# Banded-value projection jobs moved from the causal attention stage to the end of the projections, rotation matmul one job later

## The diff under test

The four jobs `bv` become the last four of the projection jobs. They are no longer issued in the causal stage; VectorE copies them out in the projections. The rotation matmul of a job is issued one step later than before, and within its step ahead of the group-mean matmul. The order of the weight units in the stream is as before.

```diff
-JOBS += [(nm, i) for nm in ("ak", "aq", "bk", "bq", "cq") for i in range(4)]
+JOBS += [(nm, i) for nm in ("ak", "aq", "bk", "bq", "cq", "bv") for i in range(4)]
-TOKEN_MAJOR = ("av",)
+TOKEN_MAJOR = ("av", "bv")
...
+                if step - 3 in RP:
+                    key = ("rt", t, step - 3)
+                    q.wait_ge(*vacant(key, b := nb.take()))
+                    q.wait_ge(*released(("pj", t, step - 3)))
+                    e.matmul(ps[b][:, :], C(CM_ROT), qn[:, RP.index(step - 3) % 2, :],
+                             start=True, stop=True).then_inc(*filled(key))
                 if step - 1 in FM:
                     key = ("hs", t, step - 1)
                     q.wait_ge(*vacant(key, b := nb.take()))
                     q.wait_ge(*at("hsq", t, step - 1))
                     e.matmul(ps[b][:, :], C(JOB_CM[JOBS[step - 1][0]]), sqh[:, FM.index(step - 1) % 2, :],
                              start=True, stop=True).then_inc(*filled(key))
-                if step - 2 in RP:
-                    key = ("rt", t, step - 2)
-                    q.wait_ge(*vacant(key, b := nb.take()))
-                    q.wait_ge(*released(("pj", t, step - 2)))
-                    e.matmul(ps[b][:, :], C(CM_ROT), qn[:, RP.index(step - 2) % 2, :],
-                             start=True, stop=True).then_inc(*filled(key))
...
-                for _ in range(bv_plan(t, j)):
-                    next(beside_scores)
...
-                q.wait_ge(*released(("bv", t, 3)))
+                q.wait_ge(*released(("pj", t, JOB["bv", 3])))
...
         def projections(t):
             for step in range(len(JOBS) + 2):
+                if 1 <= step <= len(JOBS) and JOBS[step - 1][0] == "bv":
+                    key = ("pj", t, step - 1)
+                    q.wait_ge(*full(key))
+                    e.tensor_copy(out=job_dst(t, *JOBS[step - 1]),
+                                  in_=bank_of(key)[:, :].rearrange("p (a c) -> p a c", c=64)).then_inc(*release(key))
...
-                    if j + 1 == min(9, 4 * t + 3):
-                        key = ("bv", t, h)
-                        q.wait_ge(*full(key))
-                        e.tensor_copy(out=job_dst(t, "bv", h),
-                                      in_=bank_of(key)[:, :].rearrange("p (a c) -> p a c", c=64)).then_inc(*release(key))
```

More of the change, by code:

```diff
@@ L578, in build_program @@
     NORM_GAIN = (PV_FFN1, PV_MIX, PV_FFN2, PV_FIN)
-    def bv_plan(t, j):
-        over = min(9, 4 * t + 3)
-        return 8 * (j + 1) // over - 8 * j // over if j < over else 0
     def b_blocks(t):
@@ L830, in a_tail @@
             yield
[L832 to L844, removed]
         def attention_a(t, tails, nb, side):
-            beside_scores = banded_values(t)
             nkb = 4 * t + 4
@@ L1232, in projections @@
                                in_=bank_of(key)[:, :].rearrange("p (a c) -> p a c", c=128)).then_inc(*release(key))
-                    else:
+                    elif step in FM:
                         m = FM.index(step)
```

## What the kernel has to compute

```python
x = x + 0.5 * swiglu(rmsnorm(x, ffn1_norm), ffn1_wg, ffn1_wu, ffn1_wd)
h = rmsnorm(x, mix_norm)
aq, ak, av, bq, bk, bv, cq = split(h @ w_in)             # 512 columns each
aq, ak = rope(rmsnorm(aq)), rope(rmsnorm(ak))            # per head of 64
o_a = diff_attention(aq, ak, av, lam)                    # block-causal: softmax(0) - lam * softmax(1)
o_b = chunk_band_attention(rmsnorm(bq), rmsnorm(bk), bv) # own chunk of 64 and eight before
o_c = memory_attention(rmsnorm(cq), mk, mv)              # 256 memory tokens
y = sum_n sigmoid(h @ w_gate_n + b_n) * (o_n @ w_branch_n)
x = x + y @ w_out
x = x + 0.5 * swiglu(rmsnorm(x, ffn2_norm), ffn2_wg, ffn2_wu, ffn2_wd)
out = rmsnorm(x, final_norm)                             # sequence 4096, width 1024, inner 2816
```

## Baseline

| what | value |
|---|---|
| median of the runs | 4056.42 us (4055.08 to 4060.56) |
| profiled execution, time / span of its slowest core | 4049.74 / 4048.2 us |
| TensorE / ScalarE / VectorE busy | 92% / 52% / 43% |
| causal score matmuls L882: idle before them, put down to the gain product L1468 | 25.5 us in 8 waits |
| group-mean matmul L811, rotation matmul L817 | 0.38 us each |
| square L1237, logarithm L1106, exponential L1108 (ScalarE) | 0.60, 0.68, 0.63 us |
| gain product L1468 (VectorE) | 0.75 us |
| one causal exponential L1267, 128x1024 | 0.97 us; four in a row 3.79 us |
| two successive score blocks with value matmuls between, second head of tile 3 | 1692.90 to 1695.55 us |
| copy of banded values out of PSUM, L1535 (VectorE), 128x512 | 0.69 us |

### Its profile

The page is one execution under the profiler, slowest core; times in us unless marked ns, Lnnn a source line. Parts: engine busy times, 40 slices in busy tenths (PEclk is TensorE's granted clock), DMA queues, the critical chain, the costliest instruction groups (busy, mean ns, idle before and its releaser), DMA issues.

```text
span 4048.2 us, 66818 instructions; the slowest of 8 cores (4012.6 to 4048.2 us)
## 1 busy us (share of the span) xinstructions
PE 3726.4 (92%) x23164; PEld 1925.4 (48%) x23164; DVE 1745.5 (43%) x2982; ACT 2109.9 (52%) x3200; POOL 171.1 (4%) x250
## 2 busy tenths in 40 slices
PE   7768989889998999989999899998999989999898
PEld 3434534454444545445445454454544545455553
DVE  3255433553335533454343543425434255332353
ACT  4253533634457343754448554495544964448833
POOL 0010001000010000100000000000000000000000
PEclk9989999899999999999999999999999999999999
DMA  9846998278961788227761356302463014541043
GB/s 174 146 85 122 166 186 180 63 149 171 216 153 40 184 195 207 81 74 189 214 195 37 98 176 221 136 25 84 150 204 139 17 59 168 183 157 35 25 141 120
DMA packets 106467, 543.09 MB, mean 134 GB/s; under 512 B 10784, under 2 KB 12064, under 8 KB 70048
## 3 DMA queue, kind: packets, MB, share of 16 engines
q1 hardware_dynamic: 79936, 375.00, 27.3%
q0 software_dynamic: 26208, 163.82, 24.4%
HBM read 632.33 MB, written 70.25 MB: 174 GB/s over the span
## 4 chain that ended last, share of the span: by engine, by line
PE 77%; ACT 7%; DMA 6%; DVE 5%; issue 5%; ACTq 0%; DVEq 0%; SPq 0%; POOL 0%; POOLq 0%
PE psall L742 26%; PE psall L762 14%; PE psall L866 7%; PE psall L882 4%; PE psall L910 4%; PE psall L1034 4%; PE psall L1049 3%; DMA wring<-wall 3%; PE psall L1058 2%; PE psall L723 2%; ACT ftmp L1106 2%; PE psall L798 2%; PE psall L839 2%; ACT ftmp L1108 1%; PE psall L801 1%
## 5 line engine op out<-in xcount | busy, mean ns | idle before, releaser
L742 PE MATMUL psall<-hT,wring 128*128 128x512 bf16 x5248 | 1144.2, 380 | 25.4 <-DMA wring<-scr 22.3
L742 PEld LDWEIGHTS psall<-hT,wring 128*128 128x128 bf16 x5248 | 514.5, 98 | 650.1 <-issue 37.2
L762 PE MATMUL psall<-U,wring 128*128 128x512 bf16 (+1 forms) x3344 | 634.0, 347 | 15.7 <-DMA wring<-wall 15.7
L1426 DVE TENSOR_TENSOR ftmp<-ftmp,psall 128x512 f32<-128x512 f32 x352 | 242.3, 688 | 667.9 <-ACT ftmp L1199 667.9
L762 PEld LDWEIGHTS psall<-U,wring 128*128 128x128 bf16 x3344 | 328.1, 98 | 295.4 <-issue 18.7
L1194 ACT ACTIVATE ftmp<-psall 128x512 f32<-128x512 f32 x352 | 209.9, 596 | 470.1 <-PE psall L742 439.1
L1267 ACT ACTIVATE U<-psall 128x1024 bf16<-128x1024 f32 (+3 forms) x322 | 294.2, 972 | 47.6 <-PE psall L882 31.9
L801 PE MATMUL psall<-hT,wring 128*128 128x512 bf16 x1280 | 300.9, 379 | 1.9 <-DVE bkT L1468 1.9
L1440 DVE SCALAR_TENSOR_TENSOR x_sb<-psall,x_sb 128x512 f32<-128x512 f32 (+1 forms) x152 | 92.3, 607 | 485.5 <-PE psall L762 485.5
L1146 ACT ACTIVATE U<-x_sb 128x512 bf16<-128x512 f32 x104 | 65.5, 629 | 436.4 <-DVE x_sb L1440 422.5
L910 PE MATMUL psall<-hT,wring 128*128 128x512 bf16 x768 | 233.4, 406 | 49.8 <-ACT ftmp L1292 48.6
(11 more groups left out here) (146 smaller groups left out, 4201.3 us busy)
## 6 DMA issues: line engine op xcount, KB each, us to landing
wring<-scr SPq DMA_DIRECT2D x159, 1024.0 KB, 6.4
wring<-wall POOLq DMA_DIRECT2D x91, 1024.0 KB, 12.9
wring<-scr SPq DMA_DIRECT2D x78, 704.0 KB, 4.4
wring<-scr SPq DMA_DIRECT2D x57, 768.0 KB, 4.1
wring<-wall POOLq DMA_DIRECT2D x50, 704.0 KB, 8.4
scr<-wring SPq DMA_DIRECT2D x31, 1024.0 KB, 11.6
wring<-wall POOLq DMA_DIRECT2D x39, 768.0 KB, 7.6
x_sb<-xT SPq DMA_DIRECT2D x32, 512.0 KB, 11.6
```

Source lines behind the costliest of these rows:

```text
L742: mm = e.matmul(ps[b][:, :], Wv(i, ((2 * (fc % 2) + part) * 8 + kc) * 128, 128), hT[:, kc, :], start=(kc == 0), stop=(kc == 7))
L762: mm = e.matmul(ps[b][:, cols], Wv(i, fc * 128, 128), hid(fc)[:, cols], start=(fc == 0), stop=(fc == NFC - 1))
L1426: e.tensor_tensor(out=sg, in0=sg, in1=bank_of(kg)[:, :], op=ALU.mult).then_inc(*release(kg))
```

## A guess before measuring

TensorE, 92% busy, was taken to bound the kernel; per tile 2.8 + 1.3 - 2.0 - 5.2 = -3.1 us, over eight tiles -25 us. That gave 4031 us, range 4010 to 4055 us.

## Measured

Change in run time: +0.39%.

| | before | after |
|---|---|---|
| ratio after / before, 95% interval | | **1.0039** [1.0026, 1.0052], some 16 us slower |
| undisturbed executions | 4053 to 4061 us | 4067 to 4076 us |
| profiled execution, span of its slowest core | 4048.2 us | 4065.3 us |
| mean span of the eight cores in it | 4027.1 us | 4052.0 us |

The medians over all ten executions (4056.9 and 4182.7 us) can't be compared: in several of them one die ran at a lower clock, in the kernel after more often, and the ratio leaves those out.

The account below looks back on a forecast made before the run.

Parts of the forecast that it names:

- first score later: Start of the causal stage: four value jobs add 6.9 us, the 4.55 us wait goes; first score 2.8 us later.
- steps with a rotation matmul: Projections: mean matmul waits for gain product's bank; six steps, less a gain at the first, lose 1.3 us a tile.
- first head: Causal stage's start: score blocks of 1.95 us at clock 0.50 speed up, 2.0 us back; eight matmuls less, 1.3 us.
- the three other heads: Causal stage: without eight value matmuls (1.73 us) each head comes down to the exponentials' pace, 1.3 us shorter.
- this ring: Projections: loop of mean matmul, logarithm, exponential and gain product, some 2.85 us with hand-overs, against steps of 2.55 us.
- The strongest case that I had put against the forecast: Causal stage paced by ScalarE: 0.7 us a head gained, mean-matmul loop costs 3 us a tile, 4064 us; slower had 0.11.

## Looking back

### Why the prediction was wrong

The prediction was 4031 us, 25 us faster, with a range of 4010 to 4055 us; measured was 0.39% (16 us) slower. Its four terms beside what the two traces show, per tile, as means of the eight cores over tiles 2 to 7:

| term | predicted | measured |
|---|---|---|
| first score later: four value jobs in, the wait behind the last query job out | +2.8 us | +2.87 us |
| steps with a rotation matmul | +1.3 us | +2.6 us |
| first head: full clock, eight matmuls less | -3.3 us | -3.35 us |
| the three other heads: eight matmuls less each | -3.9 us | +0.4 us |
| sum | -3.1 us | +2.6 us |

**The main cause of the slower kernel is the rotation matmul, ahead of the mean matmul and a job later.** Moved alone in the kernel before, it took the kernel to 1.0044 [1.0027, 1.006]; put back in the change, it brought the kernel to 0.9988 [0.9977, 0.9999]. The eight PSUM banks are handed out in one fixed order, and each of the three groups of a step (job, mean matmul, rotation) takes the next one. The last of the three always meets the bank of the job two steps back. Before, that was the rotation, which waited for that job's gain product anyway. In the new order it is the mean matmul, which had no need of it. Mean matmul, logarithm, exponential and gain product then form a ring that goes from job to job, 2.98 us round in place of a step of 2.52 us. With banks of their own for mean and rotation matmuls, and the rotation left as late as it was, the kernel took 0.9931 [0.9914, 0.9948] of before: the banks, not the delay, cost the time. The Trainium skill says in "Perfetto Trace Analysis", Optimizing Tensor Performance, that independent matmul groups should rotate through different banks so that emptying one overlaps the next group; this case agrees (twenty jobs in 42.1 us with banks by kind of group, in 47.0 us with the change's order), and adds that which group meets which old tenant decides it.

**The step of the rotation was right in its mechanism and too small.** The prediction named this ring, at 2.85 us for six steps less a gain at the first ones, 1.3 us a tile. The ring took 2.98 us, the hand-overs being longer than I had put them, and it set the pace of some eight steps, not six. The first ten jobs lost 1.2 us a tile, the second ten 1.4 us. This term alone was 10 us short over eight tiles; with the right size the forecast would have been about 15 us faster, still the wrong side.

**The step that failed was the other heads**, "without eight value matmuls (1.73 us) the head comes down to the exponentials' pace", put at 1.3 us a head. The value matmuls were also what kept TensorE busy while a head's weighted sums are postponed. Without them it stood still for 0.40 to 0.52 us between scores (before, 0.18 to 0.20 us, at a clock of 1.00), its granted clock fell to 0.71 over the 5 us around them, and the postponed sums ran at the lower level: in tile 3 such a head took 17.18 us, before 16.32 us. Of the 120 heads (second to fourth, tiles 3 to 7, eight cores) 74 lost some 1.5 us that way. With unread matmuls put into these gaps the 15 heads of a core took 346.3 us in all, against 359.9 us with the change and 356.6 us before. So the clock took 13.6 us; and without that loss a head gives back 0.7 us, not the 1.3 us predicted, 9 us more over the 15 heads. ScalarE is busy for 14.5 of the 15.68 us of such a head; that it keeps the head from getting shorter is read from the profile, not tested. The Trainium skill tells in "TensorE: Matmul & The Clock Gate", A second HAM failure mode: psum-queue depth-cycling, of a kernel in which frequent short idle times between matmul groups let the clock swing between its levels; this trace agrees (0.71 over 5 us, 1.00 in the head before).

I had the evidence and used it at one place only: after the 3 us wait ahead of the first score the trace of before shows a clock of 0.50, and I credited its removal. I didn't ask where the change would open new gaps. The strongest case that I had put against the forecast had both sizes nearly right, 0.7 us a head and 3 us a tile for the ring, and came to 4064 us; it lacked only the clock.

**What was right.** The first score comes 2.87 us later and the first head is 3.35 us shorter. The first head's 3.3 us came out right as a sum, in part by luck: I had put it together from three score blocks of 1.95 us that would take 1.33 us, and 1.3 us for the matmuls. In tile 3, the one I had priced, two blocks took 1.95 us and one 1.50 us, the full-clock blocks behind them 1.10 us, and with the change nearly all take 0.92 us. The wait behind the last query job and the slow clock after it are gone in every tile.

**What was left out.** In the first two tiles the causal stage gained more, 7.6 and 6.5 us, but TensorE lost 4.6 and 5.1 us again between the start of the second feed-forward block and the next tile's projections. It waits there for weights (on core 3, in tile 0, 5.0 us before and 15.6 us after; on core 1, 13.8 and 15.4 us). That the weights' arrival sets the end of these tiles is read from the traces, not tested, and the size of this loss varied: in the kernel with the value jobs moved and the rotation put back, the same stretches were only 1.3 and 1.8 us longer than before.

With both losses taken away, the rotation back and the gaps filled, the kernel took 0.9954 [0.9935, 0.9974] of before: most of the 25 us I had forecast are there once the change doesn't bring its own two losses.

### What to carry to other kernels

When operations are reordered over a fixed rotation of PSUM banks, write down for each take which tenant it meets and who frees that tenant: an operation that needs nothing can be given someone else's wait, and with the result it passes on a ring closes. Work that fills the gaps in which TensorE waits for another engine may also hold up its clock: before moving it away, look at what the gaps left behind will do to the matmuls that follow them. A releaser named by a trace is only the last to end; where two end within 0.1 us, change the one and see.

### What the runs showed of the hardware

Short gaps are enough for the clock. Three gaps of 0.40, 0.52 and 0.52 us, with score pairs of 0.39 us between them, took the granted clock from 1.00 to 0.71 over 5 us, in some heads and not in others with the same instructions (0.90 and 1.00 over a head, one behind the other on the same core). Six matmuls more per head, and it stayed at 1.00 in the heads shown. Gaps of 0.18 to 0.20 us at the same place in the kernel before left it at 1.00, and so did a single gap of 1.05 us in the first head after (its clock above is 1.00).

The rotation's sum on VectorE takes 1.15 us while GpSimd has its product of the next job in work, and 0.69 us when it has none. On the eight cores of the kernel after, all 448 sums beside a GpSimd product took 1.13 to 1.17 us, and all 64 without one 0.69 us:

```profile
1642.60 1.17 POOL L1674 TENSOR_TENSOR ftmp<-qn,cos_sb 128x512 f32<-128x512 bf16 x1 [1.92 <-DVE qn L1451]
...
1643.16 1.15 DVE L1465 TENSOR_TENSOR U<-ftmp 128x512 bf16<-128x512 f32 x1
...
1646.15 0.69 DVE L1465 TENSOR_TENSOR U<-ftmp 128x512 bf16<-128x512 f32 x1
```

These are rows of the whole core's timeline after, tile 3. By the Trainium skill ("Trainium Architecture — The Big Picture", What this means for kernel authors) the two engines share a pair of ports as an exclusive lock. The trace agrees in that the sum is longer only beside GpSimd's product (1.15 against 0.69 us); it doesn't show the lock itself.
